# A decoder layer on one core: seven quarter products in the out-projection, and another order in the last expert batch

## The edit

A block of the attention half, that is 256 tokens by 1,024 rows by 512 columns, is cut into quarters (tokens and rows and columns in two), and its eight quarter products are replaced by seven products of sums of quarters (the Winograd form of Strassen's scheme). VectorE makes four sums of the activations once, four sums of weights per block, and seven additions per block that spread a product over up to four quarters of the staged block. These sums use res and part of wk, so the pieces of the fifth slot that land there are loaded after the last block, behind the chunk that takes slot 0. The stage has four buffers in place of two. In the last batch the scatter of the first token tile moves ahead of the last expert's gate product, the spreading of g_final moves from expert 30 to expert 29 (and its copy goes to wk and xtr), the scatters of the second tile move ahead of the up product, and unread products (`keep_busy`) stand in some of the waits.

```diff
-        stage = [oTf[:, MT * S + j * CW:MT * S + (j + 1) * CW] for j in range(2)]
+        stage = [oTf[:, MT * S + j * CW:MT * S + (j + 1) * CW] for j in range(4)]
...
+        S1, S2, S3, S4 = (resf[:, j * CW:(j + 1) * CW].rearrange("p (k s) -> p k s", k=4) for j in range(4))
+        T1, T2 = (resf[:, (2 + j) * 2 * CW:(3 + j) * 2 * CW].rearrange("p (k n) -> p k n", k=4) for j in range(2))
+        T4 = wk[:, late:late + 2 * CW].rearrange("p (k n) -> p k n", k=4)
+        UP1, UP2, UP5, UP6, UP3, UP7, UP4 = range(1, 8)
...
-        FIFTH = ((res.rearrange("p t d -> p (t d)"), 8), (wk[:, late:late + 2 * CW], 2), (sames[:, :], 1), (masks[:, :], 1),
-                 (GpE2[:, :], 1), (oTf[:, KT * S - CW:KT * S], 1), (xtr.rearrange("p a b c -> p (a b c)"), 2))
+        FIFTH = ((sames[:, :], 1), (masks[:, :], 1), (GpE2[:, :], 1), (resf, 8), (wk[:, late:late + 2 * CW], 2),
+                 (xtr.rearrange("p a b c -> p (a b c)"), 2), (oTf[:, KT * S - CW:KT * S], 1))
...
             first_chunks(2, 3)
-            sp.wait_ge(s_uov, MT + 2)
-            load_fifth(0, 1)
-            sp.wait_ge(m_wr, 2)
-            load_fifth(1, len(FIFTH) - 1)
-            sp.wait_ge(s_free, WO + 16)
+            load_fifth(0, 3)
+            sp.wait_ge(u_T, 4 * 4)
+            sp.wait_ge(u_p, UNIT * 3 + UP7)
             first_chunks(3, FIRST - 1)
+            load_fifth(3, 4)
             sp.wait_ge(m_lg, 1)
-            load_fifth(len(FIFTH) - 1, len(FIFTH))
+            load_fifth(4, 6)
+            sp.wait_ge(m_hc, 2 * D // CW)
+            load_fifth(6, 7)
...
+            def product(j, i, left, right):
+                n = UNIT * j + i - 1
+                if n > 3:
+                    pe.wait_ge(u_r, n - 3)
+                for k in range(4):
+                    last = mm(ps[:, n % 4, 0:S], left[:, k, :], right[:, k, :], start=(k == 0), stop=(k == 3))
+                last.then_inc(u_p, 1)
+            def unit(j):
...
+                product(j, UP1, quarter(0, 0), b11)
+                if j:
+                    logits(2 * j - 2)
+                product(j, UP2, quarter(0, 1), b21)
+                if j:
+                    turn_block(2 * j - 1)
+                product(j, UP5, S1, T1)
+                product(j, UP6, S2, T2)
+                if j:
+                    logits(2 * j - 1)
+                product(j, UP3, S4, b22)
+                product(j, UP7, S3, t3)
+                turn_block(2 * j)
+                product(j, UP4, quarter(1, 1), T4)
...
             def last_expert(landed):
                 n, i, par = NE - 1, NB - 1, 1
-                pe.wait_ge(m_gf, 18)
-                pe.wait_ge(m_gtc, NB)
-                pe.wait_ge(m_ya, n + 1)
-                pe.wait_ge(m_yv, n + 1)
                 early = slice(0, 3 * B)
-                scatter(i, 0, early)
-                pe.wait_ge(m_xe, n + 1)
+                scatter(i, 1, early, (0, 1))
                 pe.wait_ge(m_lp, TT)
...
-                scatter(i, 1, early, (0, 1))
+                scatter(i, 1, early, (2, 3))
+                pe.wait_ge(m_lp, TT + 2)
                 gate_up(landed(1), par, 1).then_inc(m_read, 1)
-                scatter(i, 1, early, (2,))
+                keep_busy(2)
                 pe.wait_ge(m_p, 2 * n + 2)
...
-                scatter(i, 1, early, (3,))
+                keep_busy(1)
                 pe.wait_ge(m_h, n + 1)
                 pe.wait_ge(m_last[0], 16)
                 last_down(0, range(FT), 3).then_inc(m_ld, 1)
-                pe.wait_ge(m_last[1], 16)
-                last_down(1, (0, 1), 2)
+                keep_busy(1)
                 pe.wait_ge(m_lp, TT + 3)
                 pe.wait_ge(m_add, 8 * NB + 4)
                 last_scatter(0, 0, 4)
+                pe.wait_ge(m_last[1], 16)
+                last_down(1, (0, 1), 2)
+                pe.wait_ge(m_hg, 1)
+                last_scatter(0, 1, 4)
                 landed(2)
                 last_down(1, (2, 3), 2).then_inc(m_read, 1)
-                pe.wait_ge(m_hg, 1)
-                last_scatter(0, 1, 4)
+                keep_busy(1)
                 pe.wait_ge(m_lp, TT + 4)
                 last_scatter(1, 0, 0)
...
                 down(landed(2)).then_inc(m_read, 1)
                 if spread:
                     spread_gain()
+                if isinstance(i, int) and n == NE - 2:
+                    pe.wait_ge(m_gf, 18)
+                    pe.wait_ge(m_gtc, NB)
+                    pe.wait_ge(m_ya, n + 2)
+                    pe.wait_ge(m_yv, n + 2)
+                    scatter(i, 0, slice(0, 3 * B))
                 pe.wait_ge(m_xe, n + 2)
                 gate_up(landed(CHUNKS), nxt, 0).then_inc(m_read, 1)
...
+            def weight_sum(j, i):
...
+                out, a, b = ((T1, b12, b11), (T2, b22, T1), (b12, b22, b12), (T4, b21, T2))[i - 1]
+                v.tensor_tensor(out, a, b, ALU.subtract).then_inc(u_T, 1)
+            def product_add(j, i):
+                pair = oTf[:, MT * S + (j % 2) * 2 * CW:MT * S + (j % 2 + 1) * 2 * CW].rearrange("p (c n) -> p c n", c=4)
+                at = {UP1: pair, UP2: pair[:, 0:1, :], UP5: pair[:, 1::2, :], UP6: pair[:, 1:4, :], UP3: pair[:, 1:2, :],
+                      UP7: pair[:, 2:4, :], UP4: pair[:, 2:3, :]}[i]
...
+                v.tensor_tensor(at, at, ps[:, n % 4, 0:S].unsqueeze(1).broadcast_to([P, at.shape[1], S]), ALU.add).then_inc(u_r, 1)
```

More of the change, by code:

```diff
@@ L428, in hybrid_layer, with quarter, weights, tile_done @@
         assert q <= late
-        FIFTH = ((res.rearrange("p t d -> p (t d)"), 8), (wk[:, late:late + 2 * CW], 2), (sames[:, :], 1), (masks[:, :], 1),
-                 (GpE2[:, :], 1), (oTf[:, KT * S - CW:KT * S], 1), (xtr.rearrange("p a b c -> p (a b c)"), 2))
+        resf = res.rearrange("p t d -> p (t d)")
+        S1, S2, S3, S4 = (resf[:, j * CW:(j + 1) * CW].rearrange("p (k s) -> p k s", k=4) for j in range(4))
+        T1, T2 = (resf[:, (2 + j) * 2 * CW:(3 + j) * 2 * CW].rearrange("p (k n) -> p k n", k=4) for j in range(2))
+        T4 = wk[:, late:late + 2 * CW].rearrange("p (k n) -> p k n", k=4)
+        UP1, UP2, UP5, UP6, UP3, UP7, UP4 = range(1, 8)
+        UNIT = 7
+        def quarter(t, half):
+            return oT[:, 4 * half:4 * half + 4, t * P:(t + 1) * P]
+        def weights(j, half):
+            w = eslot[2 * (j % 2) + half].rearrange("p (k n) -> p k n", k=4)
+            return w[:, :, 0:S], w[:, :, S:CW]
+        def tile_done(n):
+            return UNIT * (n // 2) + (UP3, UP4)[n % 2]
+        FIFTH = ((sames[:, :], 1), (masks[:, :], 1), (GpE2[:, :], 1), (resf, 8), (wk[:, late:late + 2 * CW], 2),
+                 (xtr.rearrange("p a b c -> p (a b c)"), 2), (oTf[:, KT * S - CW:KT * S], 1))
         fifth = [v[:, j * DE:(j + 1) * DE] for v, n in FIFTH for j in range(n)]
@@ L438, in hybrid_layer @@
         m_st = sem("rwkv_sum_staged")
+        u_p = sem("unit_product_done")
+        u_r = sem("unit_product_added")
+        u_T = sem("unit_weight_sum_ready")
+        u_S = sem("activation_sum_ready")
         m_hc = sem("h_permuted")
@@ L514, in hybrid_layer @@
         grows = Gs[0:8, :]
-        gfin = mslot(0, FT, D)[:, 0, :]
+        gfin = (wk[:, late:late + HD], xtr.rearrange("p a b c -> p (a b c)"))
         lastsq = mslot(0, FT, D)[:, 1, :]
@@ L577, in load_out @@
                     j = blocks[s // 2]
-                    sp.wait_ge(s_free, WO + 8 * (1 - half) + 4 * (j // 2) + s - 3)
+                    if half == 0 and j > 1:
+                        sp.wait_ge(u_T, 4 * (j - 2) + 4)
+                        sp.wait_ge(u_p, UNIT * (j - 2) + UP7)
+                    else:
+                        sp.wait_ge(s_free, WO + 8 * (1 - half) + 4 * (j // 2) + s - 3)
                     sp.dma_start(eslot[s].rearrange("p (k n) -> p k n", k=4),
@@ L796, in _ @@
                 pool.wait_ge(m_hg, t + 1)
-                g.tensor_tensor(hg[:, t, 0:HD], res[:, t, 0:HD], gfin[:, 0:HD], ALU.mult).then_inc(m_hp, 1)
+                g.tensor_tensor(hg[:, t, 0:HD], res[:, t, 0:HD], gfin[0], ALU.mult).then_inc(m_hp, 1)
         @block.tensor
@@ L1218, in turn_block @@
             def turn_block(n):
-                pe.wait_ge(s_uov, MT + 2 + n + 1)
+                pe.wait_ge(u_r, tile_done(n))
                 for c in range(4):
-                    cols = stage[n % 2].rearrange("p (q k) -> p k q", k=4)
-                    last = pe.transpose(ps[:, n % 4, c * P:(c + 1) * P], cols[:, c, :], ident[:, :])
+                    cols = stage[n % 4].rearrange("p (q k) -> p k q", k=4)
+                    last = pe.transpose(ps[:, 4 + n % 2, c * P:(c + 1) * P], cols[:, c, :], ident[:, :])
                 last.then_inc(m_xt, 1)
@@ L1234, in logits @@
                     last.then_inc(m_lg, 1)
[L1236 to L1248, removed]
+            def product(j, i, left, right):
[6 more added lines that the diff above has]
+            def unit(j):
+                (b11, t3), (b21, b22) = weights(j, 0), weights(j, 1)
+                landed = 16 * (RB + MT + 3 + j // 2)
```

(110 more changed lines are left out.)

## What the kernel has to compute

```python
# x (1, 256, 2048) float32; everything is float32
o_da = diff_attention(...)            # (256, 1024), 8 heads
o_rw = rwkv7_time_mix(...)            # (256, 1024), 16 heads
h = x + concatenate([o_da, o_rw], -1) @ w_out          # w_out (2048, 2048)
xn = rms_norm(h, g_ffn)
# router: one of 4 groups by argmax, then the top two of its 8 experts; 32 experts of
# w_gate, w_up (2048, 512) and w_down (512, 2048)
h = h + sum over a token's two experts of gate * ((silu(xn @ w_gate[e]) * (xn @ w_up[e])) @ w_down[e])
return rms_norm(h, g_final)
```

## The kernel as it stood

| what | before |
|---|---|
| median of 3 runs | 1564.29 us (1563.69 to 1565.57) |
| the profiled execution's own time | 1564.99 us |
| span of its profile | 1563.0 us |
| TensorE matmul busy | 1287.9 us (82%) |
| VectorE busy | 474.1 us (30%) |
| ScalarE busy | 324.0 us (21%) |
| DMA moved | 479.08 MB, mean 307 GB/s |
| chain that ended last, by engine | PE 53%, DMA 45% |

### One profiled run, no edit

One profiled execution on the slowest core, in us unless ns is written; L12 is line 12 of the kernel. 1 busy time (PEld: TensorE's weight loads), 2 busy tenths in 40 slices (PEclk: granted clock), 3 DMA queues, 4 the chain that ended last, 5 costly groups with the idle time before them and its releaser, 6 DMA issues.

```text
span 1563.0 us, 22618 instructions
## 1 busy us (share of the span) xinstructions
PE 1287.9 (82%) x9436; PEld 722.8 (46%) x9436; DVE 474.1 (30%) x1122; ACT 324.0 (21%) x752; POOL 49.9 (3%) x101
## 2 busy tenths in 40 slices
PE   7999999999999999986767776766766767757766
PEld 6888888888886545532222221222222222222222
DVE  6032646777643640411201101111111111121113
ACT  1012112344432333311111111111111111110112
POOL 3000000000110000000000000000000000000001
PEclk9999999999999999998987887988988988887888
DMA  9433322222334359699999999999999999999995
GB/s 311 162 108 108 108 82 82 82 82 82 103 103 157 108 202 391 250 433 435 431 431 431 429 433 433 431 433 431 429 436 429 433 433 429 433 433 431 431 430 241
DMA packets 64669, 479.08 MB, mean 307 GB/s; under 512 B 9405, under 2 KB 28758, under 8 KB 51798
## 3 DMA queue, kind: packets, MB, share of 16 engines
q1 hardware_dynamic: 63842, 477.86, 75.0%
q10 hardware_dynamic: 756, 0.19, 0.1%
HBM read 475.94 MB, written 2.10 MB: 306 GB/s over the span
## 4 chain that ended last, share of the span: by engine, by line
PE 53%; DMA 45%; issue 1%; ACT 1%; DVE 1%; ACTq 0%; SPq 0%; DVEq 0%
DMA ring<-in_moe_w_gate_dram 20%; DMA ring<-in_moe_w_up_dram 15%; PE ps L1045 11%; DMA ring<-in_moe_w_down_dram 10%; PE ps L857 9%; PE ps L1130 7%; PE ps L1298 7%; PE ps L1317 3%; PE ps L931 2%; PE ps L1074 2%; PE ps L1325 1%; PE ps L919 1%; PE ps L1273 1%; PE ps L937 0%; PE ps L1000 0%
## 5 line engine op out<-in xcount | busy, mean ns | idle before, releaser
L1298 PE MATMUL ps<-ring,oT 128*32 128x512 f32 x2016 | 324.0, 802 | 231.8 <-DMA ring<-in_moe_w_gate_dram 146.3
L1298 PEld LDWEIGHTS ps<-ring,oT 128*32 128x32 f32 x2016 | 79.7, 141 | 472.3 <-issue 333.0
L1045 PE MATMUL ps<-xT,ring 128*128 128x256 f32 x768 | 185.1, 388 | 0.0
L2349 DVE TENSOR_TENSOR oT<-oT,ps 128x128 f32<-128x128 f32 x31 | 8.9, 288 | 518.5 <-ACT oT L1773 518.5
L1045 PEld LDWEIGHTS ps<-xT,ring 128*128 128x128 f32 x768 | 140.3, 190 | 20.6
L857 PE MATMUL ps<-xT,ring 128*128 128x256 f32 x640 | 139.4, 379 | 0.5 <-ACT ring L1537 0.5
L1317 PE MATMUL ps<-ring,oT 128*32 128x512 f32 x992 | 126.2, 654 | 16.1 <-DMA ring<-in_moe_w_down_dram 12.1
L857 PEld LDWEIGHTS ps<-xT,ring 128*128 128x128 f32 x640 | 121.3, 190 | 18.0 <-issue 1.7
L1130 PE MATMUL ps<-ring,oT 128*128 128x512 f32 x256 | 113.6, 595 | 0.8 <-ACT oT L1707 0.8
L1759 ACT COPY oT<-ps 128x512 f32<-128x512 f32 x32 | 18.7, 585 | 277.5 <-PE ps L1298 277.5
L1317 PEld LDWEIGHTS ps<-ring,oT 128*32 128x32 f32 x992 | 34.4, 118 | 87.0 <-issue 71.3
(11 more groups left out here) (373 smaller groups left out, 1293.2 us busy)
## 6 DMA issues: line engine op xcount, KB each, us to landing
ring<-in_moe_w_gate_dram SPq DMA_DIRECT2D x32, 4096.0 KB, 34.0
ring<-in_moe_w_up_dram SPq DMA_DIRECT2D x31, 4096.0 KB, 33.1
ring<-in_moe_w_down_dram SPq DMA_DIRECT2D x30, 4096.0 KB, 33.3
ring<-in_w_in_dram SPq DMA_DIRECT2D x24, 1024.0 KB, 5.1
ring<-in_w_in_dram SPq DMA_DIRECT2D x32, 768.0 KB, 4.6
ring<-in_w_out_dram SPq DMA_DIRECT2D x16, 1024.0 KB, 5.3
ring<-in_moe_w_down_dram SPq DMA_DIRECT2D x6, 1024.0 KB, 10.2
res<-in_x_dram SPq DMA_DIRECT2D x2, 1024.0 KB, 6.3
```

The lines of the kernel that those rows point to most:

```text
L1045: last = mm(ps[:, 6 + (par + c) % 2, 0:S], wv[:, k, c * P:(c + 1) * P], xT[:, kq * KQ + k, :], start=(kq == 0 and k == 0), stop=(kq == 3 a ...
L1298: last = mm(ps[c * B:(c + 1) * B, 1 + j, :], xe[:, par, k, :], w[k], start=(kq == 0), stop=(kq == 3), tile_position=(0, c * B))
```

## A guess before measuring

TensorE was taken to bound the out-projection, then the expert weight stream (DMA at 432 GB/s) the rest. 1564.3 - 6 (out-projection) - 3 (tail) = 1555.3 us, range 1551.0 to 1560.0.

## Timing with the edit

New time over old: 0.994, so faster.

The kernel after takes 1555.7 us (median of four runs, 1555.55 to 1555.7), the kernel before 1564.9 us in the same comparison: ratio 0.994, 95% interval 0.9928 to 0.9952. That is 9.2 us or 0.6% less, clear of the noise.

What follows compares the result with a forecast made beforehand.

Steps and rivals of the forecast that it cites:

- TensorE bounds the out-projection, and VectorE's sums fit beside it: Out-projection: TensorE busy in all of every stretch read; VectorE's new sums, some 9.5 us a block, fit under 15 us.
- The way that the prediction named to a slower kernel: Out-projection: VectorE's sums hold products back 2 us a block, late loads delay the stream fully; about 1569 us; slower 0.04.
- 6 us from seven products in place of eight: Out-projection: a block takes 12.5 us where it took 14 us, so four blocks save about 6 us.
- 0.3 us lost to the late loads: Behind the last block: 2.9 MB (6.7 us) of late loads mostly fill DMA pauses, losing about 0.3 us.
- 3 us in the last batch: Tail: first-tile scatters (about half of 3.63 us) leave the path behind the gate weights, 1.06 us behind the up product.
- The end follows the stream: Expert stage: DMA bounds at 432 GB/s, so an unbroken stream starting about 6 us earlier moves the end.

## Looking back

### Why the prediction was right, and which of its terms were off

The main cause of the 9.2 us: the out-projection takes TensorE 6.8 us less, and by that the weight stream of the experts, which bounds the kernel from there on, runs 5.2 to 5.3 us earlier; and the last batch is 3.8 us shorter, most of it because a scatter of 3.6 us left the path between the landing of the last gate weights and the last up product, where TensorE now also keeps its full clock. With the out-projection changed alone the kernel was 5.3 us faster, with the last batch changed alone 3.9 us, together 9.2 us. The prediction had 6 and 3, and 1555.3 us, from 1564.3 us before.

**TensorE bounds the out-projection, and VectorE's sums fit beside it: right.** TensorE was busy in 15.00 of 15 us from 605 to 620 us, VectorE in 9.35 us, where the prediction had about 9.5 us a block. Before, TensorE was not quite busy in every stretch, as the prediction had it: in the first, 575 to 590 us, it was busy in 14.22 of 15 us. A sum of 1,024 columns took 1.217 us. The Trainium skill (VectorE: DVE Perf Modes, The TRN2 errata) gives (N+151)/0.96 ns for a float32 `tensor_tensor`, by which 1,024 columns are an estimated 1.224 us; the trace agrees. The way that the prediction named to a slower kernel, VectorE holding back the products, did not come about: from 575 to 631 us VectorE waited 15.7 us for TensorE, and TensorE never waited for VectorE. It was near in the first block only, where VectorE was busy in 14.28 of 15 us. The price named for that way, about 1569 us, does not come out of its terms: 8 us held back, less 6 us saved, and 6.7 us of late loads give 1573 us.

**6 us from seven products in place of eight: a little small.** The prediction took 0.224 us for a record of 256 columns, 12.5 us a block, against 14 us before. The chain shows 12.26 us against 13.9 us, and the stage ended 6.8 us earlier.

**0.3 us lost to the late loads: too small, and by luck this made up for the term before.** The late loads are the 2.9 MB of expert 1's up weights that now land behind the last block. The stream gained 5.2 to 5.3 us of TensorE's 6.8 us, so about 1.5 us were lost. An account: the chunk for slot 0 goes out 8.8 us earlier (631.05 against 639.84 us); the 2.9 MB behind it are 6.7 us at 432 GB/s; and they fill pauses, since the kernel before moved 253 GB/s from 648 to 658 us, where 4.1 us of the 10 were free at 432 GB/s. From 636 to 658 us the loads moved at 414 GB/s, not at 432, which costs 0.9 us. 8.8 - 6.7 + 4.1 - 0.9 is 5.3 us. The prediction named the pauses, but not how it got from 6.7 us to 0.3, and it counted neither the 2 us by which the chunk leads TensorE's gain nor the lower rate. On the old out-projection, where the chunk isn't released earlier, the same late loads alone made the kernel 2.6 us slower: without the shorter stage, this order of loads costs.

**3 us in the last batch: near in size, in part by luck, and incomplete in mechanism.** The prediction counted scatter work that leaves the path, about 1.8 us ahead of the up product and 1.06 us behind it; by the traces it was 2.3 us ahead of it, 1.2 us behind it, and 0.3 us ahead of the last gate product that no run explains. It called the first tile's scatter half of 3.63 us; in fact all of the 3.63 us is that tile's, and as much as 1.8 us of the second tile's moved in ahead of the up product. What it missed is the clock and the next landing. Before, TensorE waited 2.77 us for the last gate weights and then took 5.84 us for their product, at a granted clock of 0.61; with the scatter just ahead of it the product took 3.64 us at 1.00. The scatter has its place there because the spreading of g_final (3.71 us), which stood in that wait before, moved from expert 30 to expert 29. Of the 3.6 us of scatter and the 2.2 us of clock, 1.8 us went to the second tile's scatter and 1.56 us to a wait for the up weights, whose landing now sets the start of the up product; 2.4 us are left, and 2.3 us were measured. Putting only this scatter back cost 4.5 us, all that the new order had gained. The unread products in the waits were worth 1.1 us: without them the down product took 2.96 us in place of 1.93 us.

**The end follows the stream: right.** From 697 to 1500 us DMA is at 430 to 433 GB/s in both kernels, with a share of 1.00, so a stream that starts earlier arrives earlier by the same: 5.16 us at 692 us and 5.31 us at 1509 us, over 800 us later. With the out-projection changed alone, the kernel was faster by that 5.3 us.

### What to carry to other kernels

Where a stream of weights bounds the rest of a kernel, a shorter stage ahead of it is worth what it moves the start of the unbroken stream, so count the bytes that must still land behind the release, and not TensorE's time alone. Scratch space for a faster scheme can be space that a prefetch used; the price is the part of the later loads that no pause takes up. Behind the last landing, work that doesn't need the landed data belongs ahead of it, as far as TensorE would wait there; here it also kept the matmul clock up for the product that follows.

### What the runs showed of the hardware

TensorE's clock has two levels (1.2 and 2.4 GHz; the granted clock is the share of the higher one), and in the last 40 us the level made a difference of microseconds. The product of 32 records of the last gate weights took 5.84 us (granted clock 0.61) after TensorE had waited 2.77 us, 6.16 us (0.56) after an idle time of 6.07 us, and 3.64 us (1.00) when a scatter of 3.67 us ended 0.70 us before it. The Trainium skill (TensorE: Matmul & The Clock Gate, What's actually happening) says that full speed is what activity releases and half speed the default; the three rows agree. After much shorter waits it fell as well: without the unread products TensorE waited 0.69 us, worked 1.08 us on a short product and waited 0.45 us, and the down product behind them began at full clock and fell to 0.50 in its second microsecond. With unread products in these waits the clock stayed at 1.00, which brought about 1 us.
